# Hyena filter in 16 pair rounds ahead of most projections, sine arguments in turns, modulation matrix in channel order

## The chip, the cores and the metric

One Trainium2 chip. The same program runs on all 8 of its cores, each with its own share of the output and no exchange between them. The metric is the device time of the slowest core in microseconds (us), the median of several executions. Engines: PE is TensorE, with PEld its weight loads; DVE is VectorE, ACT ScalarE, POOL GpSimd, SP the engine that issues most DMAs.

## The reference

One layer of a hybrid block over 2048 latent tokens (and 256 context tokens) with 1024 channels. What the change touches is the start: the modulated norm that feeds the input projection, and the filters of the Hyena group, which depend on the position alone.

```
def modulate(t, g, m, i):                 # rmsnorm, then scale and shift from c
    return rmsnorm(t, g) * (1.0 + m[:, :, i + 1]) + m[:, :, i]
# m = silu(c) @ ada_w + ada_b, 6 rows of 1024 channels; rows 0 and 1 are used here

def hyena_filters(L, w1, b1, w2, b2, w3, b3, freq):      # L = 2048
    feats = concatenate([t, cos(ang), -sin(ang)])        # 33 per position
    h = sin(fq[0] * (feats @ w1 + b1))                   # 64 wide
    h = sin(fq[1] * (h @ w2 + b2))
    h = (h @ w3 + b3).reshape(L, 2, HY_WIDTH)            # forward and backward filter
    h = h * exp(-t * abs(deltas))[:, None, :]
    return concatenate([h_fwd, zeros, h_bwd[:0:-1]])     # 4096 long

z_lat = h_lat @ w_in          # one input projection for all head groups
y_hy = x0 * longconv(x1 * v, filt, bias)                 # by FFT of 4096
```

## The kernel before

**Tiles.** The 1024 channels are 8 tiles of 128 partitions (index k). The tokens come in six blocks u: four of 512 latent tokens, the 256 context tokens, and a halo of 320 around the core's own tokens. A block passes these steps, all in f32, half a block (4 tiles k) at a time: `square` (ACT), `sums` parts 0 and 1 (PE, over channels), `group_rows` (ACT copy of the sums), `sums` part 2 (PE), `root` (ACT), `inverse_norm` (DVE reciprocal), `sums` part 3 (PE, spreads the result over all partitions), `normed` (DVE product), `affine` (ACT, scale and shift from the modulation), `half_precision` (DVE: a float16 value and its float16 remainder, semaphore `h_lo`). The weights are split in the same way (`split_hi` on ACT, `split_lo` on DVE).

**Projections.** `project(u)` is one unit: 8 tiles k by 3 terms = 24 matmuls of 128 x 128 weights against 512 tokens, into PSUM bank u % 2, which ACT copies out (`latent_rows`). Units 0 to 7 are the group x1v0 (two channel tiles for each of the four blocks), 8 to 11 are x1t1, 12 to 15 vt1; then come x0 and q01 with 320 tokens a unit, and the rest. `between(at)` lets other PE work in behind matmul `at` of a unit: two pieces of the late modulation (`rest_piece`, whose 512 KB come through a double buffer on POOL's queue), the `sums` of later blocks, filter slots.

**Filter.** Two layers of 64 units with sines: `layer` (PE), `argument` (ACT), `reduce_argument` (DVE, six operations on 128 x 1024, takes off multiples of 2 pi), `sine` (ACT). Then the 4096-point FFT as 128 x 32: for each of 32 values n2 `raw_filter` (L1649: two matmuls, 64 rows and 64 columns of the array each), an exp of the decay on ACT (L580), an addition and a multiplication on DVE (L1072, L1076), `filter_over_n1` (L1660: a matmul with 128 rows) and a copy on ACT (L586). These are the 32 slots, three deep (`LAG`), five in each of the units 8 to 14. Then DVE turns the result (L1098) and 16 matmuls `filter_over_n2` (L1668) run inside the units of x0 and q01.

**Modulation.** `ada_block(b)` multiplies two channel tiles k of the modulation matrix (2 MB) with the activated c; all four blocks add up into one PSUM bank. Four transposes and four small DVE operations follow (`modulation`), so scale and shift of every channel are there at once, behind the last block.

**Order.** Every engine runs its own list in program order. What is not in the list's order is held by semaphores: `f_filt` counts the products on DVE, `f_h3` the raw filters, `f_dec` the exps, `f_s1` the matmuls over n1, `f_x1` the copies, `h_mm`, `h_sq`, `h_ms`, `h_rs`, `h_xn`, `h_af`, `h_lo` the steps of the norm, `aff` the modulation, `p_mm` and `p_ev` the projections and their copies.

## Time and profile before

| | before |
|---|---|
| median of 3 executions | 976.25 us (975.64 to 976.68) |
| the profiled execution: time, span of its slowest core (4) | 976.43 us, 974.6 us |
| busy: PE, DVE, ACT, POOL | 861.7, 574.7, 448.7, 53.9 us |
| ACT: square of 128 x 2048 (L476); 8 affines of 512 (L496) | 1.9 us; 5.75 us |
| DVE: half precision of half a block (L1006, L1007) | 1.23 + 2.29 us |
| DVE: low part of the weights of 256 columns (L1025); taps of one convolution (L1033, L1034) | 2.29 us; 1.29 + 2 x 2.35 us |
| a load of 512 KB for the late modulation, issue to landing | 4.0 us (median of 32) |
| a load of 2 MB of the modulation matrix, issue to landing | 24.5 us (median of 4) |

How to read it: the span is cut by the start of the first projection (67.2 us), of x1t1 (158.2) and of x0 (257.5). Float32 matmuls stand in the trace as two records each, so `x8` is four of them; the float16 matmuls of the projections are one record each. A granted clock of 1.00 is 2.4 GHz and 0.50 is 1.2 GHz.

### The profile page before, as it was taken

How to read it: one execution, taken by the hardware profiler on the slowest of the kernel's cores; microseconds unless marked ns; L12 is line 12 of the kernel's file. 1: busy time of each engine (PE TensorE's matmuls, PEld its weight loads, DVE VectorE, ACT ScalarE, POOL GpSimd, SP SyncE). 2: the span in 40 equal slices, each digit the busy share in tenths (PEclk: the TensorE clock that was granted, in tenths of full speed). 3: DMA queues.
4: the chain of work that ended last, by engine and by line, in shares of the span. 5: the costliest groups of instructions: out<-in, count | busy, mean ns of one | idle time of the engine just before them, and what ended most of it. 6: DMA issues, size and time to landing. Idle time of an engine off the chain costs nothing.

```text
span 974.6 us, 13924 instructions; the slowest of 8 cores (966.7 to 974.6 us)
## 1 busy us (share of the span) xinstructions
PE 861.7 (88%) x5806; PEld 551.1 (57%) x5806; DVE 574.7 (59%) x755; ACT 448.7 (46%) x683; POOL 53.9 (6%) x71
## 2 busy tenths in 40 slices
PE   3538698999999999999998889999887869999996
PEld 1102233344554553466677755656676758888885
DVE  3655746834546667557778974164834766555543
ACT  3355555344352140049899222534455565445433
POOL 0001011111000000022230000000000000000000
PEclk9768889999999999899999989999978989999998
DMA  8985353344411100100002020010005826545511
GB/s 237 336 256 192 108 162 108 92 147 148 126 51 44 47 1 1 54 1 1 2 1 68 1 77 11 1 44 1 1 1 166 277 87 221 212 174 216 217 45 44
DMA packets 31099, 96.90 MB, mean 99 GB/s; under 512 B 3579, under 2 KB 17916, under 8 KB 24828
## 3 DMA queue, kind: packets, MB, share of 16 engines
q1 hardware_dynamic: 25788, 77.13, 23.8%
q0 software_dynamic: 5248, 18.88, 6.0%
q8 instruction: 46, 0.75, 0.3%
q14 instruction: 17, 0.14, 0.0%
HBM read 94.95 MB, written 1.05 MB: 98 GB/s over the span
## 4 chain that ended last, share of the span: by engine, by line
PE 63%; DVE 20%; ACT 11%; issue 3%; DMA 3%; SPq 0%; POOL 0%; POOLq 0%; ACTq 0%; DVEq 0%
PE pb L1553 21%; PE pb L2007 9%; PE pb L1995 8%; PE pb L1551 3%; PE pb L1735 2%; PE pb L1874 2%; PE pb L1660 2%; DVE arena L1359 2%; DVE arena L1149 2%; PE pb L1649 2%; PE pb L1749 2%; DMA arena<-in_mlp_w 1%; PE pb L1590 1%; PE pb L1668 1%; DVE arena L1000 1%
## 5 line engine op out<-in xcount | busy, mean ns | idle before, releaser
L1553 PE MATMUL pb<-arena 128*128 128x512 f16 (+2 forms) x1296 | 276.7, 363 | 25.6 <-DVE arena L1007 22.3
L1553 PEld LDWEIGHTS pb<-arena 128*128 128x128 f16 x1296 | 124.1, 99 | 169.6 <-issue 56.1
L512 ACT ACTIVATE arena<-pb 128x256 f32<-128x256 f32 (+2 forms) x112 | 56.9, 526 | 188.4 <-PE pb L1553 161.2
L1551 PE MATMUL pb<-arena 128*128 128x256 f16 (+1 forms) x960 | 115.6, 280 | 0.1
L1551 PEld LDWEIGHTS pb<-arena 128*128 128x128 f16 x960 | 95.5, 100 | 26.2 <-issue 10.0
L1995 PE MATMUL pb<-arena 128*128 128x256 f16 x768 | 88.3, 276 | 6.4 <-DVE arena L1497 6.4
L2007 PE MATMUL pb<-arena 128*128 128x256 f16 x768 | 86.3, 273 | 0.2 <-DVE arena L1508 0.2
L1995 PEld LDWEIGHTS pb<-arena 128*128 128x128 f16 x768 | 76.0, 99 | 16.5 <-issue 6.8
L2007 PEld LDWEIGHTS pb<-arena 128*128 128x128 f16 x768 | 75.1, 98 | 9.1 <-DVE arena L1508 0.5
L1479 DVE SCALAR_TENSOR_TENSOR arena<-arena 128x2048 f16<-128x2048 f32 x16 | 36.7, 2292 | 34.5 <-ACT arena L876 34.5
L876 ACT ACTIVATE arena<-arena 128x2048 f16<-128x2048 f32 x16 | 30.6, 1910 | 39.5 <-PE pb L2007 34.3
L1474 DVE SCALAR_TENSOR_TENSOR arena<-arena 128x2048 f16<-128x2048 f32 x16 | 36.7, 2292 | 15.4 <-ACT arena L870 15.4
L792 ACT ACTIVATE arena<-pb,WC 128x128 f32<-128x128 f32 x80 | 23.9, 368 | 26.9 <-PE pb L1874 19.1
L496 ACT ACTIVATE arena<-arena,affB,affA 128x512 f32<-128x512 f32 (+2 forms) x48 | 31.4, 739 | 9.4 <-DVE arena L1000 4.9
L1798 PE MATMUL pb<-arena 128*128 128x512 f32 (+1 forms) x80 | 34.3, 551 | 1.0 <-ACT arena L705 0.9
L1735 PE MATMUL pb<-arena,dft 128*128 128x512 f32 x64 | 31.0, 630 | 3.3 <-DVE arena L1159 3.3
L1072 DVE TENSOR_TENSOR arena<-pb,arena 128x256 f32<-128x256 f32 x32 | 13.6, 424 | 34.0 <-PE pb L1660 33.9
L895 ACT ACTIVATE arena<-pb 128x512 f32<-128x512 f32 x16 | 9.6, 597 | 51.6 <-PE pb L1995 51.6
L1139 DVE SCALAR_TENSOR_TENSOR arena<-arena,cols 128x256 f32<-128x256 f32 (+1 forms) x28 | 32.5, 1160 | 1.0
L956 POOL TENSOR_TENSOR arena<-arena 128x512 f32<-128x512 f32 (+1 forms) x20 | 26.4, 1322 | 91.2 <-ACT arena L705 91.2
L924 POOL DMA_DIRECT2D arena<-in_ada_rest x32 | 19.3, 603 | 220.0 <-PE pb L1534 163.8
L1359 DVE SCALAR_TENSOR_TENSOR arena<-arena,cols 128x1024 f32<-128x1024 f32 x24 | 30.8, 1285 | 0.9
(270 smaller groups left out, 1225.2 us busy)
## 6 DMA issues: line engine op xcount, KB each, us to landing
arena<-in_mlp_w SPq DMA_DIRECT2D x32, 1024.0 KB, 6.9
arena<-in_ada_rest POOLq DMA_DIRECT2D x32, 512.0 KB, 4.0
arena<-in_x_cols SPq DMA_DIRECT2D x8, 1024.0 KB, 10.0
arena<-in_ada_w SPq DMA_DIRECT2D x4, 2048.0 KB, 24.5
arena<-in_w_out SPq DMA_DIRECT2D x8, 512.0 KB, 7.1
arena<-in_Fm POOLq DMA_DIRECT2D x8, 256.0 KB, 4.2
arena<-in_w_q SPq DMA_DIRECT2D x2, 1024.0 KB, 6.6
arena<-in_w_k SPq DMA_DIRECT2D x2, 1024.0 KB, 6.7
```

Of the source, the lines that this page charges most:

```text
L496: ins = act.activation(xk, xk, ACT.Identity, scale=affA[:, w, a:a + 1], bias=affB[:, w, a:a + 1])
L512: ins = act.activation(d, s, func, scale=1 / WS)
L1139: ins = dve.scalar_tensor_tensor(dst, zz[:, k:k + n], wc[:, k:k + 1], dst, ALU.mult, ALU.add)
L1359: ch(dve.scalar_tensor_tensor(dst, zz[:, n * half + k:n * half + k + n], wc[:, k:k + 1], dst, ALU.mult, ALU.add))
L1474: dve.scalar_tensor_tensor(w1hl[s % 2][:, 1], w1st[s % 2], WS, w1hl[s % 2][:, 0], ALU.mult, ALU.subtract).then_inc(S("w1_lo"), 1)
L1479: dve.scalar_tensor_tensor(w2hl[s % 2][:, 1], w2st[s % 2], WS, w2hl[s % 2][:, 0], ALU.mult, ALU.subtract).then_inc(S("w2_lo"), 1)
L1551: mm = pe.matmul(pb[:, u % 2, 0:WIDTH[e]], hT[:, k, hs, c0:c0 + P], w[:, ws, k, 0:WIDTH[e]], **flags)
L1553: mm = pe.matmul(pb[:, u % 2, 0:n], w[:, ws, k, P * tile:P * tile + P], hT[:, k, hs, c0:c0 + n], **flags)
L1735: mm = pe.matmul(pb[:, 2 + 2 * half + turn, :], dft[:, turn, :], XT[:, c:c + 16, :], start=True, stop=True)
L1798: mm = pe.matmul(pb[:, 2 + 2 * g + v % 2, 0:n], rgw[:, j, 2 * d + g, :], XR[j][:, rcols(b)], start=True, stop=True)
L1995: mm = pe.matmul(pb[:, s % 4, 256 * f:256 * f + 256], w1hl[s % 2][:, ws, k, P * f:P * f + P], H2[:, k, hs, :], start=(k == 0 and f == 0 an ...
L2007: mm = pe.matmul(o, w2hl[s % 2][:, ws, f, P * i:P * i + P], AHL[s % 2][:, hs, 256 * f:256 * f + 256], start=(s == 0 and i % 2 == 0 and f = ...
```

## The change

- Features: 33 rows for each direction are loaded into a tile that DVE clears first. The arguments of the sines are scaled to turns (1 / 2 pi in the scale of `argument`), so that `reduce_argument` is round and subtract, and `sine` multiplies by 2 pi. The second layer's output is written grouped by n2.
- Filter: a round t takes two neighbouring n2 (128 positions by 2 directions q): two raw matmuls of 64 rows and 128 columns, two exps written straight into the filter tile, two additions and two multiplications, four matmuls of 64 rows (two accumulated per bank), one copy of 512. Sixteen rounds, two filter buffers. Rounds 0 to 7 stand ahead of unit 0, rounds 8 to 16 (the last only ends round 15) between units 1 and 2.
- Modulation: the matrix is stored so that block b holds all 1024 inputs for 512 outputs: shift and scale of the two tiles 2b and 2b + 1. Each block is finished by itself (copy, turn, three small operations), and block 0 of the tokens goes on by pairs of tiles.
- The norm's sums of blocks 1 and 2 stand between the rounds, those of 3 to 5 in units 3 to 8. Squares of blocks 1 to 5 are written into the place of their later half-precision tiles. Twelve of the 16 `filter_over_n2` move from x0 and q01 into units 13 to 15; the late pieces go two to a unit (2 to 7, 12 to 15) or three (8 to 11).
- Loads: the weights of x1v0 come between modulation blocks 1 and 2. Blocks 3 and 4 of x wait for `h_lo`, and block 4 for the last `f_s1` too.

```
-                ch(dve.tensor_scalar(kk, arg, 1.0 / (2 * math.pi), MAGIC, ALU.mult, ALU.add))
-                ch(dve.tensor_scalar(kk, kk, MAGIC, None, ALU.subtract))
-                for part in (6.28125, 0.0019350051879882812, 3.0199159819567e-07):
-                    ch(dve.scalar_tensor_tensor(arg, kk, -part, arg, ALU.mult, ALU.add))
-                dve.tensor_scalar(arg, arg, 3.1415925, -3.1415925, ALU.min, ALU.max).then_inc(S("f_red"), 1)
+                ch(dve.tensor_scalar(turns, arg, MAGIC, MAGIC, ALU.add, ALU.subtract))
+                dve.tensor_tensor(arg, arg, turns, ALU.subtract).then_inc(S("f_red"), 1)
...
+            def filter_step(t):                      # ACT
+                if t:
+                    over_n1_rows(t - 1)
+                if t + 1 < NPAIR:
+                    decay(t + 1)
...
+            def decay(t):
+                if t >= 2:
+                    act.wait_ge(S("f_s1"), t - 1)
+                for q in range(2):
+                    ins = act.activation(filt[t % 2][q], dbc, ACT.Exp, scale=col("negt", 2 * t + q))
+                ins.then_inc(S("f_dec"), 1)
...
+            def filter_step(t):                      # DVE
+                dve.wait_ge(S("f_dec"), t + 1)
+                for q in range(2):
+                    dve.wait_ge(S("f_h3"), 2 * t + q + 1)
+                    if t or q:
+                        dve.wait_ge(S("f_filt"), 2 * t + q)
+                    ch(dve.tensor_tensor(ftmp, pb[:, RAW_BANK[q], 0:HYW], b3bc[q], ALU.add))
...
+                    dve.tensor_tensor(filt[t % 2][q], ftmp, filt[t % 2][q], ALU.mult).then_inc(S("f_filt"), 1)
...
             def ada_block(b):
                 pe.wait_ge(S(f"ada_in{b}"), 16)
-                for k in range(2):
+                if b >= 2:
+                    pe.wait_ge(S("aff"), b - 1)
+                for k in range(KT):
                     for c in range(4):
-                        mm = pe.matmul(pb[32 * c:32 * c + 32, 0, :], cpad[:, 2 * b + k, :], ada_in[b][:, k, BLK * c:BLK * c + BLK],
-                                       start=(b == 0 and k == 0), stop=(b == 3 and k == 1))
+                        mm = pe.matmul(pb[32 * c:32 * c + 32, b % 2, P * b:P * b + P], cpad[:, k, :], ada_in[b][:, k, c, :],
+                                       start=(k == 0), stop=(k == KT - 1))
...
+            def raw_filter(t):
+                if t == 0:
+                    pe.wait_ge(S("f_sin"), 4)
+                    pe.wait_ge(S("f_arg"), 4)
+                for q in range(2):
+                    if t:
+                        pe.wait_ge(S("f_filt"), 2 * t + q - 1)
+                    r = slice(64 * q, 64 * q + 64)
+                    pe.matmul(pb[:, RAW_BANK[q], 0:HYW], h2[r, P * t:P * t + P], w3s[r, :], start=True, stop=True
+                              ).then_inc(S("f_h3"), 1)
+
+            def filter_over_n1(p):
+                pe.wait_ge(S("f_filt"), 2 * p + 2)
...
+                for q in range(2):
+                    for o in range(2):
+                        r = slice(64 * o, 64 * o + 64)
+                        mm = pe.matmul(pb[:, 4 + o, 0:HYW], Fm[r, p % 4, q, :], filt[p % 2][q][r, :], start=(q == 0), stop=(q == 1))
+                mm.then_inc(S("f_s1"), 1)
```

On PE, from the turn of the modulation to the second unit of x1v0, this stood before (L1626 turns the modulation, L1553 is a projection, L1590, L1598 and L1605 are the norm's sums, L1534 a late piece):

```order
L1626 MATMUL pb<-ident,arena 128x128 x4
L1553 MATMUL pb<-arena 128x512
L1590 MATMUL pb<-arena,ones 32x512 x4
L1553 MATMUL pb<-arena 128x512 x2
L1590 MATMUL pb<-arena,ones 32x512 x4
L1553 MATMUL pb<-arena 128x512 x4
L1598 MATMUL pb<-arena,ones 32x128 x4
L1553 MATMUL pb<-arena 128x512 x3
L1534 MATMUL pb<-arena 32x256 x4
```

and this stands there now, from the last rounds ahead of unit 0 to the first ones behind unit 1 (L1754 the raw filter, L1767 the matmuls over n1, L1695 a block of the modulation, L1702 its turn, L1680 a projection, L1729, L1734 and L1741 the norm's sums):

```order
L1754 MATMUL pb<-arena 128x256 x2
L1767 MATMUL pb<-arena 128x256 x4
L1695 MATMUL pb<-arena 32x128 x32
L1702 MATMUL pb<-ident,arena 128x8
L1680 MATMUL pb<-arena 128x512 x48
L1754 MATMUL pb<-arena 128x256 x2
L1767 MATMUL pb<-arena 128x256 x4
L1729 MATMUL pb<-arena,ones 32x512 x8
L1754 MATMUL pb<-arena 128x256 x2
L1767 MATMUL pb<-arena 128x256 x4
L1734 MATMUL pb<-arena,ones 32x128 x4
```

Units 0 and 1 are now 48 matmuls with nothing between them; the sums of block 1 moved behind them, among the rounds.

On ACT, behind the last argument, this stood before (L468 sine, L486 root, L506 the weights' high part, L545 the modulation's copy, L496 affine, L476 square):

```order
L468 ACTIVATE arena<-arena 128x1024 x2
L486 ACT_TABLE_LOAD
L486 ACTIVATE arena<-pb,eps_c 128x128
L506 ACTIVATE arena<-arena 128x8x256
L545 ACTIVATE arena<-pb 128x512
L496 ACTIVATE arena<-arena,affB,affA 128x512 x8
L476 ACTIVATE arena<-arena 128x2048 x2
```

and now, between units 1 and 2, for the norm of block 1 (L542 copies the sums, L547 root, L572 exp, L578 the copy behind the matmuls over n1, L559 affine):

```order
L542 ACTIVATE arena<-pb 128x512
L578 ACTIVATE arena<-pb 128x2x8x32
L572 ACTIVATE arena<-arena,cols 128x256 x2
L547 ACT_TABLE_LOAD
L547 ACTIVATE arena<-pb,eps_c 128x128
L578 ACTIVATE arena<-pb 128x2x8x32
L572 ACT_TABLE_LOAD
L572 ACTIVATE arena<-arena,cols 128x256 x2
L578 ACTIVATE arena<-pb 128x2x8x32
L572 ACTIVATE arena<-arena,cols 128x256 x2
L559 ACTIVATE arena<-arena,affB,affA 128x512 x4
```

The root now stands between exps, with a table load on either side of it.

## Rows read from the trace of the kernel before

**Rows 1.** By stretch: its us; busy PE, PEld, DVE, ACT, POOL; PE clock; DMA

```profile
0.00:67.20 67.20, 26.84 (x116) 8.86 (x116) 38.88 (x41) 29.31 (x28) 2.23 (x11) 0.75 0.87 274
67.20:158.20 91.00, 77.16 (x479) 26.74 (x480) 48.22 (x32) 44.45 (x58) 11.57 (x18) 0.86 0.49 160
158.20:257.50 99.30, 93.44 (x510) 38.99 (x509) 54.79 (x87) 43.63 (x85) 10.79 (x21) 0.98 0.41 128
...
170.00:190.00 20.00, 18.62 (x101) 7.77 (x100) 19.50 (x25) 6.75 (x16) 2.13 (x4) 0.99 0.21 71
```

**Rows 2.** PE's waits, 60 to 170 us: line, releaser, us, times, longest

```profile
PE pb L1553 <- DVE arena L1007: 22.3, 2, 13.9
```

**Rows 3.** Busy by stretch, as rows 1, around a change of clock

```profile
28.00:34.00 6.00, 4.97 (x24) 0.99 (x24) 5.01 (x5) 1.93 (x2) 0.00 (x0) 0.51 1.00 337
34.00:40.00 6.00, 5.93 (x48) 1.67 (x44) 2.52 (x3) 2.64 (x3) 0.00 (x0) 1.00 0.99 336
```

**Rows 4.** Timeline of PE and its copies: start us, us, engine, line

```profile
152.12 1.07 ACT L512 ACTIVATE arena<-pb 128x512 f32<-128x512 f32 x1 [2.17 <-PE pb L1553]
...
158.65 1.04 ACT L512 ACTIVATE arena<-pb 128x512 f32<-128x512 f32 x1 [5.46 <-PE pb L1553]
...
190.66 0.70 PE L1649 MATMUL pb<-arena 64*64 64x256 f32 x4
...
196.65 0.70 PE L1660 MATMUL pb<-arena 128*128 128x256 f32 x2
197.19 1.24 PE L1553 MATMUL pb<-arena 128*128 128x512 f16 x5
...
203.50 0.70 PE L1649 MATMUL pb<-arena 64*64 64x256 f32 x4
```

**Rows 5.** The chain that ended last, in order of time: start us, us, what

```profile
102.67 1.00 PE pb L1590 x8
...
108.61 0.91 PE pb L1605 x8
...
154.24 0.57 PE pb L1534 x8
...
261.05 0.86 PE pb L1668 x2
```

**Rows 6.** Timeline of the start and of single operations: start us, us, engine, line

```profile
10.14 5.32 PE L1578 MATMUL pb<-arena 128*128 128x512 f32 x8 [10.14 <-DMA ident<-in_ident]
...
15.75 0.69 DVE L983 TENSOR_SCALAR arena<-arena 128x1024 f32<-128x1024 f32 x1
16.48 3.74 DVE L985 SCALAR_TENSOR_TENSOR arena<-arena 128x1024 f32<-128x1024 f32 x3
...
43.37 1.06 ACT L468 ACTIVATE arena<-arena 128x1024 f32<-128x1024 f32 x1 [4.56 <-DVE arena L986]
...
72.14 0.60 ACT L481 ACTIVATE arena<-pb 128x512 f32<-128x512 f32 x1 [5.70 <-PE pb L1590]
...
76.39 4.48 DVE L1000 TENSOR_TENSOR arena<-arena,pb 128x2048 f32<-128x2048 f32 x2 [1.58 <-PE pb L1605]
...
87.97 1.02 ACT L512 ACTIVATE arena<-pb 128x512 f32<-128x512 f32 x1
...
163.93 1.28 ACT L580 ACT_TABLE_LOAD   x1
165.22 0.51 ACT L580 ACTIVATE arena<-arena,cols 128x256 f32<-128x256 f32 x1
...
192.10 0.42 DVE L1072 TENSOR_TENSOR arena<-pb,arena 128x256 f32<-128x256 f32 x1 [0.91 <-PE pb L1660]
```

**Rows 7.** Small matmuls: the chain's row of L1723, then two rows of the timeline

```profile
289.68 1.18 PE pb L1723 x16
...
36.06 1.92 PE L1566 MATMUL pb<-arena 128*32 128x512 f32 x16
...
37.92 0.42 PE L1598 MATMUL pb<-arena,ones 128*32 128x128 f32 x8
```

More of the change, by code:

```diff
@@ L605, in spectrum @@
                                    ).then_inc(S("f_spec"), 1)
+            argument(0)
+            argument(1)
+            sine(0)
+            square(0, 0)
+            sine(1)
+            argument(2)
+            square(0, 1)
+            argument(3)
+            sine(2)
+            sine(3)
+            group_rows(0)
+            root(0)
+            act.wait_ge(S("filter_in"), 16 * 8)
+            decay(0)
+            filter_step(0)
+            ada_rows(0)
+            filter_step(1)
+            filter_step(2)
@@ new lines, in _ @@
+            ada_rows(1)
+            affine(0, 0)
+            filter_step(3)
+            affine(0, 1)
+            split_hi(0)
+            filter_step(4)
+            filter_step(5)
+            ada_rows(2)
+            affine(0, 2)
+            filter_step(6)
+            filter_step(7)
+            ada_rows(3)
+            affine(0, 3)
+            square(1, 0)
+            square(1, 1)
+            latent_rows("x1v0", 0)
+            filter_step(8)
+            latent_rows("x1v0", 1)
+            group_rows(1)
@@ L607, in halo_rows @@
+            split_hi(G["vt1"])
+            modulation_row(0)
+            for i in range(1, 4):
+                latent_rows("x1t1", i)
+            split_hi(G["x0"])
+            latent_rows("vt1", 0)
+            for i in range(3):
+                spectrum(4 * i)
+                if i == 2:
+                    modulation_row(1)
+                latent_rows("vt1", i + 1)
             def halo_rows(name, i):
@@ L1547, in project @@
                 for k in range(KT):
+                    if before is not None:
+                        before(k)
                     for m, (ws, hs) in enumerate(TERMS):
@@ L1671, in _ @@
[L1671 to L1683 removed]
+            ada_turned(3)
```

642 lines of the change are left out of this document (353 added, 289 removed).

## The prediction

> **What bounds the kernel now.** I read the busy time by stretch first. From 67.2 us on TensorE (PE) is the bound: it is busy 77.2 of the 91.0 us in which it projects x1v0 and 93.4 of the 99.3 us of x1t1 and vt1; ahead of 67.2 us it is busy 26.8 us [rows 1]. So a change ahead of x0, whose first projection starts at 257.5 us, is worth what it does to two dates: when PE may start projecting, and how long it needs from there. The list of waits then names what PE lacks in the x1v0 stretch: 22.3 us for the half-precision copy of the input (L1007), 13.9 of them before the first projection [rows 2]. The rest of what is lost there is clock: granted 0.51 from 28 to 34 us, where PE has gaps, and 1.00 in the next six, where it has work almost without a break [rows 3].
>
> Pieces of PE's work by their start times [rows 4, 5]. The copies of two units that follow each other start at 152.12 and 158.65 us: a unit with two pieces of the late modulation takes 6.53. A piece is 0.57, so a bare unit is 5.39; I take 5.35. A unit with five filter slots repeats after 203.50 - 190.66 = 12.84 us; less 5.35 and 1.14 that is 6.35, or 1.27 a slot. The norm's matmuls for one block of 512 tokens are 3.4 us (two of 1.0 and one of 0.91 [rows 5], one of 0.42 [rows 7] and a start), about 2.5 for a small block. Sixteen units, 32 pieces, 32 slots and five norms: 85.6 + 18.2 + 40.6 + 15.3 = 159.7 us. They take 257.5 - 67.2 = 190.3, so 30.6 us are waits and slow clock.
>
> **The change, part by part.**
>
> *Sines.* The reduction of one argument is six VectorE (DVE) operations, 0.69 + 0.69 + 3.74 + 0.69 = 5.8 us [rows 6]. It becomes two, 0.69 + 1.2 = 1.9. The gain on the chain is smaller: in ScalarE's (ACT) new order a square of 1.8 us stands ahead of arguments 2 and 3, and PE's second layer stands behind sums that wait for a square. Walked with those durations, the last sine is done at 39.3 us against 44.4 now [rows 6]. Its output is now written with a 256-byte stride. The ACT copy with such a stride takes 1.02 us for 512 elements where the plain one takes 0.60 [rows 6], so sines of 1024 cost 0 to 0.9 us more each; I take 0.9 twice, as the copy is the same pattern, and have 40.2.
>
> *DMA order.* The features are 33 rows twice, half the bytes, but wait for a DVE memset of 2048 elements, not in the trace; between nothing and 2.24 us (the product of 2048 elements, 4.48 for two [rows 6]). The first matmul starts at 10.14 [rows 6]; I leave it there, since fewer bytes stand ahead. The weights of the first group come ahead of the last two modulation blocks; no wait of mine ends on any of them.
>
> *Filter.* 32 slots of 1.27 = 40.6 us leave the projections. Instead there are 16 rounds (a pair of n2 each): raw filter, two matmuls with 64 rows; then four with 64 rows over n1, in two row halves that can run side by side. Bounds for the four from the nearest rows: 0.54 (one 128-row matmul's pitch now, 196.65 to 197.19 [rows 4], if the halving were free) and 4 x 0.54 = 2.2 (one after the other). The 8 matmuls of 64 rows and 128 columns of L1723 take 1.18 us [rows 7] where one by one at half of that pitch (0.27) they would take 2.2: they overlap. I take 1.2, and 0.7 for raw. Around it, DVE needs 4 x 0.46 = 1.82 us a round (add and multiply for each of two, 0.42 each and the semaphore between them), and ACT 1.3: an exp is 0.51 alone and some 0.1 less behind another, a copy of 512 is 0.60, 0.5 behind another [rows 6]. Nothing covers these rounds: eight stand ahead of the first projection, eight between units 1 and 2.
>
> *Modulation.* Four blocks, each 8 x 4 matmuls with 128 columns. The same number of columns in 8 matmuls of 512 takes 1.92 us now, and one group of four with 128 columns 0.42 [rows 7]; eight of those would be 3.4. So a block is 1.9 to 4.7 us (64 records at the 74 ns of L1723's 16 in 1.18). I take 4.1, between the two upper values, since the records are many and short.
>
> *Table loads.* Sine, root and exp now alternate: the changed ACT stream has seven loads up to unit 2 where the present one has four up to the filter. A load is 1.28 us and the next ACTIVATE starts at its end, 165.22 after 163.93 [rows 6]; three more are 3.85 us, most of it in rounds 9 to 14. The Trainium skill, "ScalarE: Activation LUTs", "What ACT_TABLE_LOAD costs", puts a drain of about 1.38 us on each switch: by that the same three cost 8 us. By the row the load and the start of the next function are 1.29 us together, so the trace disagrees and the sum is without it.
>
> *The walk to unit 0.* Each step waits for the last named before it. Last sine 40.2; copy, sums, root with its load 42.5; exp table and four exps 45.5; modulation block 0 on PE 41.7 to 45.8; raw filter, round 0 on DVE (with the bias row) 49.0; reciprocal 49.95 (it is 47.1 now); broadcast 53; modulation 0 and the first half of the product with the norm 56.2; block 1 of the modulation ends at 57.4; round 2 at 60.0; modulation 1 at 62.2; half-precision 64.5; other product 66.8; round 3 and its half-precision 70.5; split of the weights 72.8; rounds 4 and 5 at 77.5; modulation 2 at 79.6; half-precision 83.0; rounds 6 and 7: 86.8 on PE; block 3 to 90.9; its turn and three small operations: 92. There unit 0 may start, against 67.2 now. Its last tiles are ready at 95.5 and wanted at about 96. Bounds: 86 (modulation blocks of 1.9 us, sines without the stride) to 97 (raw and n1 at half clock).
>
> *Between unit 1 and unit 2.* Units 0 and 1 end at 102.7. Then, by the same walk: round 8 104.8, root of block 1 with its load 111.1, reciprocal 112.1, exp table 113, round 10 113.9, product 116.2, round 11 118.0, product 120.3, round 12 122.1, half-precision 125.6, round 13 127.4, half-precision 130.9, round 14 132.8, ACT to exp 15, table and root 135.2, reciprocal 136.2, round 15 138.0, n1 139.3. That is 37 us, of which the norms of two blocks (6.8 us of PE) are work that PE does now too. Half clock in it adds 1.5.
>
> *Units 2 to 15.* 14 x 5.35 + 32 x 0.57 + norms of blocks 3 to 5 (8.5) + 12 of the 16 spectrum matmuls, moved ahead of x0, 12 x 0.86 [rows 5] = 10.3: 111.9 us. Waits by the walk: ACT makes the squares of block 3 only after eight affines, a copy of a projection and a weight split, 2.6 us late for unit 3; block 4's 3.3 us late for unit 5; block 5's 2.3 for unit 7. Piece 16 in unit 9 waits for the first modulation row, which stands on ACT behind the affine of block 5, itself behind 6.2 us of conv taps on DVE: 3.7. Three pieces a unit come every 2.35 us where a double-buffered load lands 4.0 us after its issue (median) and POOL wakes late for it: 1.5 more. Together 13.4. Slow clock after them and after the exposed rounds: between 0 and the 30.6 - 22.3 = 8 us that waits do not explain now; I take 6.
>
> *Sum.* 92 + 10.7 + 36.9 + 1.5 + 111.9 + 13.4 + 6 = 272.4 us at x0, with 10.3 us of spectrum done: now the same point is 257.5 + 10.3 = 267.8. So +4.6 us. Behind x0 the instructions on PE are the same, and the DVE work that the spectrum stood beside is done earlier; I count nothing. The profiled execution took 976.43 us (span 974.6), the median is 976.25: 976.25 + 4.6 = 980.8, say **980.5 us**.
>
> **Rivals.**
> *1. Faster: the exposed rounds run at DVE's own pace.* If the round trips overlap between units 1 and 2, DVE's work is the bound: 8 x 1.82 + 2 x 0.95 + 2 x 2.3 + 7.0, with 2 us at the ends, is 30 instead of 38.4, and ACT is earlier for unit 3 by as much: 972 us. It decides once that stretch is under about 33 us. For it: DVE is busy 19.5 of 20 us from 170 to 190 in a like loop [rows 1]. Against: there the exps and matmuls have a slot's time of slack; here each round waits for n1, copy and exp of the one before, and two roots with table loads stand between.
> *2. No waits behind unit 2.* Squares are asked for 2 to 3 us too early only if ACT is as late as walked. Without the 11.9 us of waits and half of the slow clock: 966.
> *3. Half clock throughout.* By the walk PE is busy about 60% from 42 to 92 us and between units 1 and 2. At 0.50 a round costs 1.3 us more, 16 rounds, half of it on the chain, and units start slow: +8, 988. For it: 28 to 34 us, busy 5.0 of 6 us and still at 0.51 [rows 3].
> *4. A change of function costs its load row twice (1.28 us more each):* 3 x 1.28 = +4, 985. Against it: 165.22 behind 163.93 [rows 6]. It is what the rule of the Trainium skill named above would make of it.
> *5. That the rounds do not leave the projections* is excluded: behind unit 2 PE's list has no filter matmul but the last stage.
>
> **Chances.** Forecast 0.46, rival 1 0.20, rival 2 0.12, rival 3 0.18, rival 4 0.04. Alone the forecast ranges 975 to 986. The range leaves out the far part of rivals 2 and 3: 966 to 990. A measurement tells 0.2%, 2 us, from no change: faster (below 974.3) is most of 1, all of 2, 0.30; within 0.2% is the low end of the forecast and the rest of 1, 0.18; slower 0.52.
>
> **What would show it.** Start of unit 0 at 92 us (86 to 97); unit 2 about 37 us after unit 1's end; waits of 2 to 4 us in units 3, 5, 7 and 9; no filter matmul in a projection behind unit 2; x0 at about 272 us, seen in the first matmul of 320 columns. Wrong if unit 0 starts before 84 or the exposed stretch is under 33 us (then faster), or if x0 comes as forecast and the rest of the kernel differs by over 2 us.

## The result and the profile after

The changed kernel takes 1.0215 times the time before, with a 95% interval of 1.0197 to 1.0233: 2.15% slower, where 0.4% slower was forecast (980.5 us, range 966 to 990). The kernel before gave 975.94 us as the median of six. A kernel on eight cores is sometimes disturbed as a whole; of the six executions of the changed kernel, 996.49 to 1103.29 us, the ratio uses the undisturbed ones, 996.5 and 998.5. The profiled execution took 998.53 us, its slowest core (0) spans 996.6. The forecast is wrong, in size and not in sign: +21 us where I had +4.6.

First the span and mean granted clock of the cores, from the changed kernel's trace; before, these clocks were 0.939 to 0.945.

```profile
core 0: 996.6 us, clock 0.908
core 1: 992.4 us, clock 0.909
core 2: 981.7 us, clock 0.936
core 3: 982.6 us, clock 0.935
core 4: 991.8 us, clock 0.911
core 5: 983.4 us, clock 0.916
core 6: 975.9 us, clock 0.935
core 7: 981.7 us, clock 0.935
```

So the cores fall into two kinds: 0, 1, 4 and 5 at 0.91, the others at 0.935. Then core 0's busy time by stretch (columns as in [rows 1]: stretch, its us, busy PE, PEld, DVE, ACT, POOL, clock, DMA share, GB/s).

```profile
0.00:88.10 88.10, 50.26 (x400) 30.33 (x400) 38.62 (x68) 38.73 (x53) 3.84 (x14) 0.77 0.61 185
88.10:100.00 11.90, 11.88 (x50) 4.98 (x50) 1.92 (x2) 6.16 (x5) 1.07 (x2) 0.88 0.87 255
100.00:140.00 40.00, 32.28 (x169) 18.67 (x170) 28.36 (x41) 26.13 (x40) 1.63 (x3) 0.66 0.36 104
140.00:170.00 30.00, 28.12 (x151) 9.59 (x150) 15.83 (x10) 16.23 (x20) 3.36 (x5) 0.77 0.62 182
170.00:250.00 80.00, 71.41 (x403) 24.70 (x402) 46.57 (x37) 28.63 (x40) 10.73 (x20) 0.79 0.45 139
250.00:292.80 42.80, 38.19 (x184) 15.84 (x183) 8.81 (x5) 12.70 (x18) 2.69 (x6) 0.91 0.39 123
```

The walk to unit 0 and the exposed rounds are where the forecast put them. Nobody forecast the 0.79 of 170 to 250 us: TensorE (PE) is busy for 71.4 of 80 us there, and before, it read 0.98 in such a stretch [rows 1]. Cut into pieces of one microsecond, core 0's clock reads 0.81 in every one in which PE works through, from 93 to 110, 141 to 154, 158 to 229 and 237 to 252 us. Between these stretches it reads mostly near 0.50, with two short returns to 0.81 (114 to 116 and 131 to 137 us), and behind 253 it reads 1.00. On cores 0, 1, 4 and 5 it is so, on 2, 3, 6 and 7 never. No core of before has such a reading in its profiled execution. Core 6 in comparison, two of the same stretches:

```profile
140.00:170.00 30.00, 25.18 (x176) 9.53 (x173) 20.27 (x12) 18.48 (x22) 4.53 (x7) 1.00 0.53 175
170.00:250.00 80.00, 69.47 (x426) 25.93 (x427) 43.08 (x35) 25.82 (x37) 11.11 (x21) 0.94 0.57 179
```

0.81 lies between the two levels of 1.2 and 2.4 GHz. The Trainium skill, "TensorE: Matmul & The Clock Gate", section "Seeing it yourself", describes a peak-current limiter that takes a whole die to 13/16 of the clock, 0.8125, when three of its cores run dense matmuls, and holds it while the load lasts. The number agrees with the traces. The condition doesn't: before, all eight cores are as dense from 170 to 250 us (busy 78.3 to 79.4 of 80) at 1.00. Nor does the extent, as pairs of cores show it here and not dies, and it ends at 252 us though the load goes on.

Dates on the timeline (start us, us, engine, line), core 0: unit 0 (with unit 1), unit 2, and x0's first matmul, of 320 columns.

```profile
88.12 11.86 PE L1680 MATMUL pb<-arena 128*128 128x512 f16 x48 [0.66 <-DVE affA L1117]
...
139.98 2.31 PE L1680 MATMUL pb<-arena 128*128 128x512 f16 x7
...
292.78 0.57 PE L1680 MATMUL pb<-arena 128*128 128x320 f16 x3
```

The same on core 6:

```profile
86.78 10.53 PE L1680 MATMUL pb<-arena 128*128 128x512 f16 x48 [0.66 <-DVE affA L1117]
...
136.16 2.32 PE L1680 MATMUL pb<-arena 128*128 128x512 f16 x5
...
273.19 0.57 PE L1680 MATMUL pb<-arena 128*128 128x320 f16 x3
```

Before, x0 began at 260.8 us on core 0 and at 255.5 on core 6:

```profile
260.81 0.57 PE L1553 MATMUL pb<-arena 128*128 128x320 f16 x3
...
255.49 0.57 PE L1553 MATMUL pb<-arena 128*128 128x320 f16 x3
```

Less the 10.3 us of spectrum that are done earlier now, x0 is 21.7 us late on core 0 and 7.4 on core 6 (7.8 on core 7, 8.8 on core 3, 12.9 on core 2). The spans of cores 0 and 6 grew by 22.5 and 8.6 us: the loss is all ahead of x0. So there are two parts. On the four cores that never read 0.81 x0 is 7 to 13 us late, 9 on average; on cores 0, 1, 4 and 5 it is 16 to 23 us late, 20 on average. Between core 0 and cores 3, 6 and 7 the difference is some 14 us.

PE's waits from 138 to 293 us, core 0 (line, releaser, us in total, times, longest):

```profile
PE pb L1659 <- DMA arena<-in_ada_rest: 8.5, 3, 4.5
PE pb L1729 <- ACT arena L537: 5.6, 3, 2.4
PE pb L1659 <- ACT arena L607: 0.8, 1, 0.8
```

The late squares (L1729) and the modulation row (L607) are the forecast ones, smaller than forecast. The loads of the late modulation cost 8.5 us (6.0 to 9.8 on the cores without 0.81, 1.8 to 7.7 on cores 1, 4 and 5) where I had 1.5. Two waits make up nearly all of it on core 0:

```profile
230.32 1.08 PE L1659 MATMUL pb<-arena 128*32 128x256 f32 x8 [3.56 <-DMA arena<-in_ada_rest]
...
265.37 1.08 PE L1659 MATMUL pb<-arena 128*32 128x256 f32 x8 [4.49 <-DMA arena<-in_ada_rest]
```

### The profile page after: what moved, and what is told of

It reads as the page before. It is cut to its first block, busy times and chain, and to the rows that moved or that the text cites. A ratio compares the mean times of both kernels' runs of the same rounds, so it can differ in the third digit from the quotient of the medians.

```text
span 996.6 us, 14256 instructions; the slowest of 8 cores (975.9 to 996.6 us)
## 1 busy us (share of the span) xinstructions
PE 882.5 (89%) x6002; PEld 574.1 (58%) x6002; DVE 563.4 (57%) x751; ACT 452.2 (45%) x674; POOL 52.7 (5%) x71
## 4 chain that ended last, share of the span: by engine, by line
PE 64%; DVE 14%; ACT 11%; DMA 6%; issue 4%; SPq 1%; POOL 0%; POOLq 0%; ACTq 0%; DVEq 0%
PE pb L1680 22%; PE pb L2179 8%; PE pb L2167 8%; DMA arena<-in_ada_rest 3%; PE pb L1678 3%; PE pb L1907 2%; PE pb L2046 2%; PE pb L1659 2%; DVE arena L1484 2%; DMA arena<-in_mlp_w 2%; DVE arena L1274 2%; PE pb L1921 2%; PE pb L1767 1%; PE pb L1729 1%; PE pb L1970 1%
## 5 line engine op out<-in xcount | busy, mean ns | idle before, releaser
L1680 PE MATMUL pb<-arena 128*128 128x512 f16 (+2 forms) x1296 | 280.3, 374 | 0.7 <-DVE affA L1117 0.7
L1680 PEld LDWEIGHTS pb<-arena 128*128 128x128 f16 x1296 | 128.0, 101 | 152.9 <-issue 71.5
L1678 PEld LDWEIGHTS pb<-arena 128*128 128x128 f16 x960 | 95.6, 100 | 26.1 <-issue 10.0
L2167 PEld LDWEIGHTS pb<-arena 128*128 128x128 f16 x768 | 75.8, 99 | 16.3 <-issue 6.8
L2179 PEld LDWEIGHTS pb<-arena 128*128 128x128 f16 x768 | 75.1, 98 | 9.1 <-DVE arena L1633 0.5
L971 ACT ACTIVATE arena<-arena 128x2048 f16<-128x2048 f32 x16 | 30.6, 1911 | 39.3 <-PE pb L2179 34.0
L1135 DVE SCALAR_TENSOR_TENSOR arena<-arena 128x2048 f16<-128x2048 f32 (+2 forms) x14 | 29.9, 2137 | 24.5 <-ACT arena L595 24.4
L559 ACT ACTIVATE arena<-arena,affB,affA 128x512 f32<-128x512 f32 (+2 forms) x48 | 32.1, 739 | 15.2 <-DVE arena L1097 12.9
L1659 PE MATMUL pb<-arena 128*32 128x256 f32 x256 | 24.3, 457 | 9.3 <-DMA arena<-in_ada_rest 8.5
L1729 PE MATMUL pb<-arena,ones 128*32 128x512 f32 (+2 forms) x96 | 15.3, 735 | 18.6 <-ACT arena L537 18.6
L965 ACT ACTIVATE arena<-arena 128x2048 f16<-128x2048 f32 x16 | 30.5, 1903 | 2.1 <-DMA arena<-in_mlp_w 2.1
```

Source lines behind the costliest of these rows:

```text
L559: ins = act.activation(xk, xk, ACT.Identity, scale=affA[:, w, k:k + 1], bias=affB[:, w, k:k + 1])
L1659: mm = pe.matmul(pb[32 * c:32 * c + 32, REST_BANK, at:at + 2 * P], cpad[:, k, :], ada_rest[n % 2][:, c, :], start=(k == 0), stop=(k == KT ...
L1678: mm = pe.matmul(pb[:, u % 2, 0:WIDTH[e]], hT[:, k, hs, c0:c0 + P], w[:, ws, k, 0:WIDTH[e]], **flags)
L1680: mm = pe.matmul(pb[:, u % 2, 0:n], w[:, ws, k, P * tile:P * tile + P], hT[:, k, hs, c0:c0 + n], **flags)
L2167: mm = pe.matmul(pb[:, s % 4, 256 * f:256 * f + 256], w1hl[s % 2][:, ws, k, P * f:P * f + P], H2[:, k, hs, :], start=(k == 0 and f == 0 an ...
L2179: mm = pe.matmul(o, w2hl[s % 2][:, ws, f, P * i:P * i + P], AHL[s % 2][:, hs, 256 * f:256 * f + 256], start=(s == 0 and i % 2 == 0 and f = ...
```

## Experiments

Twelve kernels. The times before them are 976.4 to 976.8 us in their groups.

### 1. The parts of the change that have nothing to do with the exposed rounds

**e1_turns** is the kernel before with nothing but the sines' argument in turns:

```
- ch(dve.tensor_scalar(kk, arg, 1.0 / (2 * math.pi), MAGIC, ALU.mult, ALU.add))
- ch(dve.tensor_scalar(kk, kk, MAGIC, None, ALU.subtract))
- for part in (6.28125, 0.0019350051879882812, 3.0199159819567e-07):
-     ch(dve.scalar_tensor_tensor(arg, kk, -part, arg, ALU.mult, ALU.add))
- dve.tensor_scalar(arg, arg, 3.1415925, -3.1415925, ALU.min, ALU.max)
+ ch(dve.tensor_scalar(kk, arg, MAGIC, MAGIC, ALU.add, ALU.subtract))
+ dve.tensor_tensor(arg, arg, kk, ALU.subtract)
```

> The kernel before with only the sine arguments in turns (two DVE operations instead of six for each argument). Theory: DVE gives back some 4 us for each of four reductions, the last sine ends about 5 us earlier, but the weights of x1v0 land at 49 us whatever the sines do, and ACT splits them ahead of the modulation's copy; so the first projection starts 2 to 3 us earlier, near 64.5 us, and the time is about 973.5 us. Rival (the reductions are the whole chain to the first projection): 4 to 5 us, 971.5. Granted clock from 158 to 257 us: 0.98 to 1.00 on every core, no stretch at 0.81.

Measured: 972.9 us, ratio 0.9961 (0.9943 to 0.9979). Unit 0 begins at 64.96 us instead of 67.24 on core 4. The walk's reading of the sines holds.

**e2_pairs_in_units** adds the filter by pairs, with the rounds inside units 8 to 13, three to a unit:

```
- SLOT_AT = (1, 6, 11, 16, 21)
+ SLOT_AT = (2, 10, 18)
+ RAW_BANK = (6, 2)
- NSLOT = FFT2 + LAG
+ NPAIR = FFT2 // 2
+ NSLOT = NPAIR + 1
```

> The kernel before with sine arguments in turns and with the filter in 16 pair rounds, but the rounds inside units 8 to 13 (three in a unit), where the 32 slots stood; modulation, norm and loads as before. Theory: PE pays 16 x 1.75 = 28 us instead of 40.6, covered by nothing else, so x0 starts about 12.6 + 2.7 us earlier: about 961 us, no stretch at 0.81. Rival A (the long stretches of granted clock 0.81 on four cores of the changed kernel come from the concurrent matmuls of 64 rows): these stretches show between 158 and 230 us on some cores and the slowest core is 10 us or more later, 972 or over. Rival B (three rounds a unit with conv taps on DVE between them are too tight): waits of PE for DVE, 3 to 6 us of the gain lost.

Measured: 960.9 us, ratio 0.9841 (0.9820 to 0.9862). It beats both kernels. A round on PE reads so, beside the float16 of its unit (core 7):

```profile
184.61 0.70 PE L1676 MATMUL pb<-arena 64*128 64x256 f32 x4
185.14 1.03 PE L1689 MATMUL pb<-arena 64*128 64x256 f32 x8
186.10 0.64 PE L1561 MATMUL pb<-arena 128*32 128x256 f32 x8
```

From start to start raw is 0.53 us and n1 0.96, so a pair is 1.49 where two slots were 2.54. The four n1 matmuls in two row halves overlap; I had 1.2. The profile shows no 0.81: pairs of row halves don't bring it by themselves.

**e3_thin_slots** is e2 with 4 instead of 256 columns in rounds 1 to 15 on PE; those parts of the filter are left out.

> As the version with pair rounds in units 8 to 13, but all rounds but the first multiply 4 columns instead of 256 on PE (the filter's values are left out; DVE, ACT and DMA as there). Units 8 to 15 become nearly pure float16 matmuls with two pieces each, as units 2 to 12 are in the changed kernel, but PE comes into them from a busy stretch. Theory D (a long run of dense float16 matmuls brings the 0.81): some cores are granted 0.81 for tens of us from 158 us on, and the slowest core is 5 to 12 us later than the others in it. Theory R (what brings it is the thin, half-clocked stretch ahead of the dense one, on all cores at once): no such stretch, about 938 us.

Measured: 958.4 us, ratio 0.9806 (0.9789 to 0.9824), 2.5 us under e2 where some 20 were expected. A miss: a round of 4 columns still holds PE, n1's eight records for 0.59 us (1.03 in e2) and raw's for 0.25 to 0.39, and rounds wait for VectorE (DVE), 3.0 us in all on core 7. That this is the whole of the miss isn't shown. What it does settle is that a denser run of float16 units doesn't bring the 0.81 either; no core has it in the profile.

### 2. The loads of the late modulation

**e4_small_loads** is the changed kernel with a quarter of each late modulation load; the other three quarters of that modulation are left out (the first is multiplied four times).

```
- pool.dma_start(ada_rest[n % 2], dr["ada_rest"][n].rearrange("p (c n) -> p c n", c=4)
+ pool.dma_start(ada_rest[n % 2][:, 0], dr["ada_rest"][n].rearrange("p (c n) -> p c n", c=4)[:, 0]
```

> The changed kernel with each load of the late modulation cut to a quarter (128 KB; three quarters of the matrix are left out and the matmuls read the first quarter four times). Theory: PE's waits for these loads (6 to 10 us by core) go, and undisturbed cores end 6 to 9 us earlier, near 973; the stretches at 0.81 stay on some cores, which then end 12 to 15 us later, so 986 to 991 us. Rival (the clock falls because PE stalls on these loads): no stretch at 0.81, 974.

Measured: 988.8 us (988.6 to 993.0), with 0.81 on cores 0 and 1 alone, at the same times. On core 4, without it, the span is 967.5 us, x0 begins at 263.85 (changed kernel, cores 2, 3, 6 and 7: 273.2 to 280.4) and the waits from 136 us to x0 are

```profile
PE pb L1729 <- ACT arena L537: 7.0, 3, 3.0
PE pb L1659 <- ACT arena L607: 2.7, 1, 2.7
PE pb L1659 <- DMA arena<-in_ada_rest: 1.0, 1, 1.0
```

So the load waits of 6 to 10 us are real, and they are the larger part of what a core without the 0.81 loses: less the spectrum's 10.3 us, x0 is then at 253.6 to 259.7 us on cores 2 to 7, within 1 us of before or ahead of it (255.5 to 261.3) but for core 2, which is 5 us later (254.7 before). On cores 2, 3, 6 and 7 that is 6 to 15 us earlier than in the changed kernel; up to 3.7 of these lie ahead of unit 2 already. Where the waits of the changed kernel stand tells more. On core 0 the first of the two rows above, 3.6 us, is in unit 10, which has three pieces, and SyncE (SP) had issued the 1 MB load of x0's weights at 220.64 us; a load of the late modulation takes 6.0 us (median) from 215 to 235 us against 3.8 from 170 to 200. The second, 4.5 us, is in unit 13, which has two pieces, behind two more loads of 1 MB issued at 251.04 and 251.62. Beside x blocks 4 and 5, from 138 to 170 us, the median is 4.5 us and PE waits 0.4. So the waits come where big loads run beside, and not only with three pieces to a unit; that these loads are the cause isn't tested by itself. The waits are not what brings 0.81.

### 3. What brings 0.81

At first I held (theory R) that it follows from the thin, half-clocked exposed stretch. Two kernels test that from both sides.

**e5_fill** puts eight matmuls of ones behind each of rounds 8 to 16:

```
+ if t >= 8:
+     if t == 8:
+         pe.wait_ge(S("p_ev"), 1)
+     for m in range(NFILL):
+         pe.matmul(pb[:, 0, P * (m % 4):P * (m % 4) + P], ones[:], ones[:], start=True, stop=True)
```

> The changed kernel, and behind each of its filter rounds 8 to 16 (the exposed stretch) eight more float32 matmuls of 128x128 ones into a bank that nobody reads; they compute nothing and are extra work. Theory R (the steady granted clock of 0.81 on some cores follows from the stretch in which every core's TensorE is thin and at half clock before the dense units): with the gaps filled the clock in the exposed stretch reads 0.95 to 1.00 instead of 0.66, no core shows a spell of 0.81 between 140 and 250 us, the slowest core comes within 3 us of the others, and the time is that of the undisturbed cores of the changed kernel, 982, plus what the fill lengthens the stretch by (9 x 8 x 0.22 = 15.8 us of work, of which the rounds' waits on VectorE hide at least half): 980 to 990. Rival P (the spell belongs to the dense units themselves, whatever stood before them): spells of 0.81 on at least two cores as before, and 998 or more.

Measured: 1000.5 us. Core 3's stretches:

```profile
100.00:146.00 46.00, 44.52 (x313) 33.89 (x310) 30.40 (x42) 28.75 (x44) 1.63 (x3) 0.81 0.30 93
...
170.00:250.00 80.00, 71.45 (x406) 24.95 (x405) 48.24 (x38) 30.25 (x43) 10.78 (x20) 0.80 0.45 144
```

The stretch is filled, and the 0.81 now reads on almost without a break from 92 to 252 us on cores 2, 3, 6 and 7. So it begins with units 0 and 1, ahead of the exposed stretch.

**e7_pause** is e2 with nine steps of thin work and waits between units 1 and 2:

```
+ for j in range(NPAUSE):
+     if j:
+         pe.wait_ge(S("pool_init"), 5 + 8 * j)
+     for m in range(6):
+         r = slice(64 * (m % 2), 64 * (m % 2) + 64)
+         mm = pe.matmul(pb[:, 4 + m % 2, 0:HYW], ones[r, :], w3s[r, :], start=True, stop=True)
+     mm.then_inc(S("adaT"), 1)
```

> The kernel with pairs inside the units (960.9 us), and between units 1 and 2 nine steps on TensorE that compute nothing needed: each six float32 matmuls of 64 rows and 256 columns, and then a wait of some 2.5 us on eight small fills of GpSimd, which imitates the thin exposed stretch of the changed kernel with nothing else of it. The stretch is 9 x (1.6 to 2.8 + 2.5) = 37 to 48 us long; the wait for the second block's halves (12 us) is hidden in it. Theory R: the clock reads 0.5 to 0.7 in the stretch, and behind it some cores show a steady 0.81 for tens of microseconds: 960.9 + 25 to 36 + 10 to 15 = 996 to 1012. Rival P: no spell, 986 to 997.

Measured: 1006.2 us, ratio 1.0315 (1.0288 to 1.0341). The time is in R's range, but for another reason: the 12 us wait that I meant to hide stands ahead of unit 0, so all the pause, 45 us, is lost. The clock speaks against R (core 7): 0.64 in the pause and, behind it, half clock at the waits and 1.00 between them; no 0.81.

```profile
78.00:130.00 52.00, 27.85 (x142) 16.24 (x139) 6.95 (x4) 8.10 (x9) 21.30 (x73) 0.64 0.17 59
...
170.00:250.00 80.00, 71.08 (x431) 31.38 (x429) 53.52 (x72) 39.30 (x67) 10.87 (x18) 0.89 0.43 133
```

Its matmuls multiply ones, as e5's fill does, so it imitates the timing of the rounds, not their data. Together with e5, R falls; e9 below speaks against it too, with real rounds.

Two candidates ahead of 92 us are left: the loads, which stop at 60 us and start again at 88 just as PE turns dense (B), and the rounds inside the walk (W).

**e8_late_blocks** holds back the loads:

```
  if u == 2 and half == 0:
      sp.wait_ge(S("ada_mm"), 8)
+     sp.wait_ge(S("p_mm"), 2)
```

> The changed kernel, its loads of x block 2 and all that stand behind them on SyncE's queue held until unit 1 has ended (p_mm 2), so that no x load is under way while units 0 and 1 run. Theory B (the 0.81 begins because the loads start again at about 300 GB/s at the moment at which TensorE turns dense, both at 88 to 92 us): no core shows 0.81 from 94 us on, nor later, and the time is that of the undisturbed cores, 980 to 985. Theory W (it comes from the rounds inside the walk): the spells stay, on some cores, from 94 to 252 us, and the time is 996 to 1001.

Measured: 997.6 us, ratio 1.0203 (1.0171 to 1.0235). From 88 to 100 us the DMA engines are down to a share of 0.27 (0.87 before the edit), and now all eight cores read 0.81 from 92 or 94 to some 252 us. B falls. Core 0:

```profile
88.00:100.00 12.00, 11.35 (x48) 5.05 (x49) 2.41 (x5) 6.16 (x5) 1.07 (x2) 0.90 0.27 87
...
170.00:250.00 80.00, 71.22 (x401) 24.38 (x399) 46.58 (x37) 27.96 (x39) 10.24 (x19) 0.79 0.46 139
```

**e9_plain_walk** moves rounds 0 to 7 out of the walk; on PE, and alike on ScalarE (ACT) and DVE (three loads of the filter's matrix on POOL's queue move behind them):

```
  ada_block(0)
- filter_step(0)
- filter_step(1)
  sums(0, 3)
  ...
  if i == 2:
-     filter_step(8)
+     for t in range(9):
+         filter_step(t)
```

> The changed kernel with filter rounds 0 to 7 moved out of the walk of the first group to the place behind unit 1, in front of rounds 8 to 16, on all engines. The walk ends at 65 us as in the run with all rounds inside units 9 to 14, units 0 and 1 at 76, and the exposed stretch has 17 rounds of about 2.9 us at VectorE's own pace (0.69 x 4 a round) or up to 4.1 us: unit 2 at 125 to 146 against 140. Theory W (rounds inside the walk bring the 0.81): no spell, 975 to 990. Theory B (loads that start with the dense units): x block 2 is loaded as units 0 and 1 run here too, so spells as in the changed kernel, 990 to 1003.

Measured: 984.7 us, ratio 1.0080 (1.0048 to 1.0112). No core reads 0.81 in the profile. In four of its six executions (981.1 to 985.5 us) the lowest mean clock of a core is 0.931; in the other two (999.6 and 1021.2 us) two and four cores are at 0.919 or less, as at least two are in each of the six of the changed kernel. Core 3: unit 0, unit 2, and the stretch behind.

```profile
63.99 13.02 PE L1680 MATMUL pb<-arena 128*128 128x512 f16 x48 [1.92 <-DVE affA L1117]
...
132.65 2.33 PE L1680 MATMUL pb<-arena 128*128 128x512 f16 x10
```

```profile
170.00:250.00 80.00, 66.98 (x430) 25.11 (x423) 42.52 (x34) 25.41 (x36) 11.24 (x20) 0.95 0.59 178
```

Unit 0 is 25 us earlier than on core 3 of the changed kernel and the exposed stretch 19 us longer. All 17 rounds stand right ahead of unit 2 here, in part at half clock (0.50 from 112 to 124 us on core 0), and no 0.81 follows: it isn't the rounds as such, but the eight in the walk. 997.5 less 984.7 is 13 us; some 5 of them are that unit 2 begins at 132.7 instead of 136 to 140. But this kernel also starts its dense units at 64 us instead of 88. Two more tell that apart.

**e12_late_start** adds a wait of 80 small fills of GpSimd ahead of unit 0 to e9:

```
+ for m in range(NPAUSE):
+     pool.memset(WC.rearrange("p n c -> p (n c)"), 0.0).then_inc(S("pool_init"), 1)
+     pool.wait_ge(S("pool_init"), 5 + m + 1)
...
+ pe.wait_ge(S("pool_init"), 5 + NPAUSE)
```

> The run with rounds 0 to 7 behind unit 1 (984.7 us, no 0.81 in its profile), in which TensorE waits ahead of unit 0 for 80 small fills of GpSimd, 23 to 27 us, so that the dense units start at about 88 us, as in the changed kernel, with no round in front of them. If the late start is what brings the 0.81: it is there on some cores from about 92 us on for some 160 us, and the time is 984.7 + 22 to 27 + 13 = 1018 to 1026. If it needs the rounds' work in the walk: no 0.81, and 984.7 + 15 to 27 = 1000 to 1012, as x blocks are ready earlier by as much as the wait is long.

Measured: 1011.6 us, ratio 1.0354 (1.0303 to 1.0405). Units start at 92.02 us on core 5, later than in the changed kernel, and no core reads 0.81:

```profile
92.00:104.00 12.00, 11.98 (x45) 4.96 (x46) 0.00 (x0) 1.71 (x3) 0.00 (x0) 0.80 0.01 1
...
170.00:250.00 80.00, 66.96 (x440) 24.68 (x438) 52.93 (x41) 34.70 (x47) 11.04 (x20) 0.94 0.51 163
```

(The 0.80 of the first row is no steady reading: four microseconds at half clock behind the idle PE, then 1.00.) The start alone isn't the cause.

**e11_thin_walk** is the changed kernel, its walk in place, with 4 columns in PE's matmuls of rounds 1 to 7:

```
+ n = 4 if 1 <= t < 8 else HYW
- pe.matmul(pb[:, RAW_BANK[q], 0:HYW], h2[r, P * t:P * t + P], w3s[r, :], start=True, stop=True
+ pe.matmul(pb[:, RAW_BANK[q], 0:n], h2[r, P * t:P * t + P], w3s[r, 0:n], start=True, stop=True
```

> The changed kernel with TensorE's matmuls of filter rounds 1 to 7, which stand in the walk, 4 columns wide instead of 256 (those parts of the filter are not computed; ScalarE and VectorE do as much as before, so the walk takes nearly as long: unit 0 at 82 to 88). If TensorE's work in these rounds is what the 0.81 comes from, no core shows it, and the time is 975 to 983. If it is the late start of the dense units, or the work of the other engines, some cores still read 0.81 from 94 to 252 us and the time is 990 to 999.

Measured: four executions, 977.7, 981.4, 994.8 and 1025.9 us. The first two are some 18 us under the changed kernel, of which again some 5 are an earlier unit 2; the profile is of the second. In the third, cores 0 and 1 have a mean clock of 0.904 and 0.911. On core 7 the clock reads 1.00 and 0.94 where the changed kernel's core 0 has 0.88 and 0.79.

```profile
88.00:100.00 12.00, 12.00 (x74) 5.71 (x74) 1.93 (x5) 4.34 (x7) 0.55 (x1) 1.00 1.01 321
...
170.00:250.00 80.00, 67.12 (x411) 24.74 (x409) 42.51 (x34) 25.01 (x36) 10.57 (x20) 0.94 0.56 173
```

DMA, ACT, DVE and the order of everything are those of the changed kernel; only the width of PE's work in seven rounds of the walk is taken away, and in the profile the 0.81 is gone on all cores.

A profile is one execution. How often two cores or more have a mean clock of 0.921 or less can be read from all of them: with the wide rounds in the walk (the changed kernel, e4, e5 and e8) in 18 of 18; without them (e1, e2, e3, e6 and e9 to e12; e7's pause lowers every mean) in 10 of 39, the last two of e11 among them; and in 7 of 25 of the kernel before, measured beside the experiments (995.7 to 1064.4 us). What stands behind these means where there is no trace isn't shown; the reading itself can come without that work, as e10 below shows. So PE's work in the walk, on all eight cores and ahead of the dense units, is what makes it come every time, not the only thing that can bring it. Why it does, and why in one execution it is cores 0, 1, 4 and 5 and in others another set, stays open.

### 4. The exposed rounds themselves

**e6_units_channels** keeps the changed kernel's modulation by channels, first group and sines, but has the rounds inside units 9 to 14:

```
+ SLOT_UNIT = 9
- RAW_BANK = (6, 7)
+ RAW_BANK = (6, 2)
+ if at in SLOT_AT and 0 <= 3 * (i - SLOT_UNIT) + SLOT_AT.index(at) < NSLOT:
+     filter_step(3 * (i - SLOT_UNIT) + SLOT_AT.index(at))
```

> The modulation in channel order, the first group by tile pairs, the sine arguments in turns and the filter by pairs as in the changed kernel, but the sixteen rounds stand inside projection units 9 to 14, three to a unit, and none before unit 2; the spectrum stands beside x0 and q01 as in the kernel before. If the exposed rounds are what costs, and channel order by itself gains: unit 0 starts at 55 to 60 us (the eight rounds of the walk, some 30 us, are gone from 88), x0 at about 224 us (179 us of units and rounds in the run with pairs inside the units, less about 15 of its 32 us of waits, as blocks come by halves), and the time is 935 to 945. Rival: the loads of modulation, x blocks and late modulation collide once nothing slows the walk, unit 0 stays near 65 and units 2 to 7 wait as long as before: 955 to 962, no gain over the pairs in the units. No spell of 0.81 under R.

Measured: 965.7 us, ratio 0.9903 (0.9883 to 0.9922). It is nearer to the rival, and worse than its range: 19 us under e9, so placing the rounds in the open is dear (e6 also has the sums of blocks 1 and 2 inside units, where e9 has them in the open), but no gain over e2. Unit 0 begins at 61.3 to 64.9 us, not at 57, and on core 7 PE waits from 50 us to x0 for

```profile
PE pb L1726 <- ACT arena L539: 15.1, 3, 10.7
PE pb L1699 <- ACT arena L567: 8.5, 3, 4.8
PE pb L1753 <- DVE arena L1131: 6.0, 1, 6.0
PE pb L1677 <- DVE arena L1107: 4.6, 1, 4.6
```

I took it that the squares (L539) are late because ACT stands waiting for PE's sums and DVE's products of the block before, not because it is full. That can be ordered differently.

**e10_early_squares** does it:

```
  latent_rows("x1v0", 1)
+ square(3, 0)
  group_rows(2)
  root(2)
+ square(3, 1)
  ...
- half_precision(0, 1)
- split_lo(0)
  modulation(2)
- half_precision(0, 2)
+ half_precision(0, 1)
  modulation(3)
+ split_lo(0)
```

> The run with the rounds inside units 9 to 14 and modulation in channel order (965.7 us), with the squares of x blocks 3, 4 and 5 on ScalarE one block earlier than there, and modulation blocks 2 and 3 on VectorE ahead of the weights' low half, so that unit 0 doesn't wait for them. In that run TensorE waited 15.1 us for squares (10.7 at 112 us) and 8.5 us for the turned modulation rows ahead of unit 0 (at 64.9). If both waits go and the work behind them isn't late in another way: unit 0 at 61 to 62, no wait for squares over 1 us, and 965.7 - 3 - 13 = 950, 944 to 956. Rival: the chain of a block (squares, sums, root, scaling, affine, halves) is bound by VectorE and ScalarE together and units 4 and 6 wait for its halves instead: 959 to 965. No 0.81 in either.

Measured: 951.1 us, ratio 0.9749 (0.9730 to 0.9768), as expected, and the fastest here: 25 us under the kernel before, 47 under the changed one. Unit 0 begins at 58.7 to 61.2 us, x0 at 230.9 to 234.3. Core 7's waits from 55 us to x0; 4.3 us for a square are left of the 15.1:

```profile
PE pb L1756 <- DVE arena L1134: 6.0, 1, 6.0
PE pb L1680 <- DVE arena L1110: 4.7, 1, 4.7
PE pb L1734 <- ACT arena L544: 4.3, 1, 4.3
```

The profiled execution of this kernel took 966.4 us, and in it cores 2 and 3 read 0.81 from some 496 to 650 us, about as long as from 93 to 252; their spans are 964.5 and 961.9 us where core 7's is 947.8. So the reading is no speciality of the changed kernel. What is special is that there a low clock comes in every execution.

## Why the prediction was wrong

**The date of x0 before** was read 3 us early. The prediction has it at 257.5 us; on core 4 the first matmul of 320 columns is at 260.48, behind 1.8 us in which PE turns the late modulation. With that date the sum's 272.4 us are 1.6 us late and not 4.6, or 3.4 with the 1.8 us of turns that it leaves out.

**The walk to unit 0** held: 88.1 us on core 0 (86.8 to 90.6 on the others) where I had 92 with bounds of 86 and 97. A modulation block took 1.95 to 3.64 us, not 4.1, and the rounds beside it were dearer than walked when at half clock: the four n1 matmuls 0.96 us at full clock and up to 2.2 at half, where I had 1.2. The two errors have opposite signs, so the date is better than its terms. Core 0 has both in one place: a round at half clock, then block 3.

```profile
81.12 0.63 PE L1754 MATMUL pb<-arena 64*128 64x256 f32 x1
81.19 2.26 PE L1767 MATMUL pb<-arena 64*128 64x256 f32 x7
83.38 3.29 PE L1695 MATMUL pb<-arena 128*32 128x128 f32 x64
```

**The exposed stretch** held too: 36.9 and 1.5 for half clock in the forecast, 40.0 us on core 0, and from the end of units 0 and 1 at 97.3 to 136.2, 38.9 us, on core 6. Rival 1 (30 us, VectorE's own pace) is refuted by DVE's 28.4 busy of 40 us. Unit 2 began at 140.0 us, the sum of the forecast having 139.6 to 141; that it agrees so well is luck in part, as unit 0 came 3.9 us early, and units 0 and 1 (11.9 us, at 0.81 from 92 us on, for 10.7) and the stretch (40.0 for 36.9) took 4.3 us longer. Up to there the prediction stands.

**"Three pieces a unit ... 1.5 more"** was mis-sized: 8.5 us on core 0, 6.0 to 9.8 on the cores without 0.81. I took one landing time for every load, the median of 32. The waits stand where a load takes longer, beside the 1 MB loads for x0 and q01, one of core 0's two in a unit with only two pieces. e4 bounds the price by its absence: 6 to 15 us at x0. On core 0 the sum of the waits is nevertheless near the forecast, 14.9 us for 13.4, as the other waits were 5.5 us smaller: two errors that nearly cancel.

**"Slow clock after them and after the exposed rounds: between 0 and the 8 us ... I take 6"** is the step that failed. The bound came from what the clock cost before, at its two levels; the change brought a third reading, 0.81, for 160 us on four cores. From the start of unit 2 to x0 core 0 takes 152.8 us; less 14.9 of waits, the forecast's 111.9 of work and 1.8 of turns, 24.2 us are left for the clock, and for errors in the work, where I had 6. The same sum gives 21 to 24 us on cores 1, 4 and 5 and 8 to 11 on the others: by it the 0.81 is worth 14 us, and even without it the term was 2 to 5 us too small. The comparison of the slowest core's span with core 3's (996.6 and 982.6) gives 14 as well, e9 and e11 less their earlier unit 2 give 8 to 13. Rival 3 had a clock that is too low, but half clock in the thin stretches, +8, not a lower one in the dense units. No rival named the reading that the Trainium skill describes in the section named above. By its condition, three dense cores on a die, the kernel before would have had it as well; what would have served here was to take the number, 13/16, as the price of a rival: 3/13 more on some 11 units of 5.27 us (10.53 us for two on core 6) is 13.

998.5 less the excess of the load waits (7) and the 0.81 (14) is 977.5, a little under what was forecast. The waits in units 3, 5, 7 and 9 were there, 6.4 us on core 0 and 9.3 on core 6 against 11.9. Rival 2 (no waits, 966) did not happen.

**Rival 4**, the drain at a table switch: a load is followed by its function at once also in the changed kernel, 108.57 after 107.28, so the trace goes on disagreeing with the Trainium skill.

```profile
107.28 1.28 ACT L547 ACT_TABLE_LOAD   x1
108.57 0.37 ACT L547 ACTIVATE arena<-pb,eps_c 128x128 f32<-128x128 f32 x1
```

**Why it is slower at all.** PE bounded the projections, but its filter slots there were cheap, 1.27 us each, and 0.75 by pairs. The change took 24 us (e2's) of PE work out of units and put it where each round is a round trip of 4 us between three engines: 16 rounds, 8 of them in the walk and 8 behind unit 1. e9 to e6 puts the exposed placing at 19 us, with the same work of the filter; the gain of the channel order, about 3 to 6 us at unit 0 (58.7 to 61.2 in e10, 62.2 to 67.1 in e1 and e2), can't pay for it. On top come the waits for loads and the 0.81. The 0.81 is some 8 to 14 of the 21 us, and it is the price of something that the change makes certain rather than creates.

## What to carry to other kernels

A chain of small steps across engines belongs beside work that PE does anyway; in the open, each step costs its round trip. When an edit moves work to where loads run, take the loads' landing time from a stretch with the same neighbours (3.8 us became 6.0 beside a 1 MB load). And read the clock core by core: a die's mean of 0.92 hid two cores at 0.81 for 160 us, and such a core set the time.
